# A hybrid attention and RWKV-7 layer on 8 cores: thirteen early weight loads issued one per half-tile state update

### Which function is being tuned?

```python
h = rms_norm(x, attn_norm_g[l])
z = h @ w_in[l]                                   # (1024, 2560)
attn_out = sliding_window_attention(q, ka, va, attn_sinks[l])
zs = zr + (zr_prev - zr) * rwkv_mu[l]
rwkv_out = rwkv7_time_mix(...)                    # S = S*w + (S a) b + v k, token by token
x = x + jnp.concatenate([attn_out, rwkv_out], axis=-1) @ w_out[l]
h = rms_norm(x, mlp_norm_g[l])
x = x + jnp.square(jax.nn.relu(h @ w_up[l])) @ w_down[l]
return rms_norm(x, final_norm_g)
```

### What was edited?

SyncE's list of loads ended with the remaining units and then all 16 early pieces (`len(SLOTS)` is 16), each as soon as its buffer was free. Now only the first three pieces (`SOON`) are issued so; before each of the other thirteen SyncE waits for one more state update. What follows in SyncE's order, the load of the core's own x among it, comes after them. No other engine's work is changed.

```diff
@@ -249,6 +249,10 @@
 TURN = 3
+SOON = 3
...
@@ -612,8 +616,12 @@
                 sp.dma_start(dst[:], src).then_inc(consts_in, 16)
-            for q in range(3, N_IN + len(SLOTS)):
+            for q in range(3, N_IN + SOON):
                 load_w(q)
+
+            for i in range(len(SLOTS) - SOON):
+                sp.wait_ge(done["state"], i + 1)
+                load_w(N_IN + SOON + i)
 
             wait_full(sp, "tr_v", OWN)
```

### What did one profiled run look like?

One profiled execution on the slowest core, in us unless ns is written; L12 is line 12 of the kernel. 1 busy time (PEld: TensorE's weight loads), 2 busy tenths in 40 slices (PEclk: granted clock), 3 DMA queues, 4 the chain that ended last, 5 costly groups with the idle time before them and its releaser, 6 DMA issues.

```text
span 447.5 us, 15016 instructions; the slowest of 8 cores (441.4 to 447.5 us)
## 1 busy us (share of the span) xinstructions
PE 415.6 (93%) x6554; PEld 356.4 (80%) x6554; DVE 318.9 (71%) x501; ACT 246.6 (55%) x410; POOL 166.6 (37%) x182
## 2 busy tenths in 40 slices
PE   6999999999999969999888899899998999999993
PEld 5787888888999868888778787778887788888882
DVE  1972945544698566777758585786489899999993
ACT  4941000000536164768666666657735888787871
POOL 3836886322377462737455462740210000000000
PEclk9799999999999998999999999999999999999998
DMA  7987112112164760000000000010146999999901
GB/s 226 325 292 241 47 29 69 51 43 53 40 189 131 248 190 5 4 4 5 3 5 5 4 4 4 4 51 3 50 142 194 260 314 348 349 308 325 368 26 47
DMA packets 16049, 56.05 MB, mean 125 GB/s; under 512 B 2160, under 2 KB 2160, under 8 KB 15984
## 3 DMA queue, kind: packets, MB, share of 16 engines
q1 hardware_dynamic: 15984, 55.09, 38.6%
HBM read 54.56 MB, written 0.52 MB: 123 GB/s over the span
## 4 chain that ended last, share of the span: by engine, by line
PE 57%; issue 26%; ACT 6%; DVE 5%; POOL 3%; DMA 1%; POOLq 0%; SPq 0%; ACTq 0%; DVEq 0%
PE bank L1615 18%; PE bank L1562 16%; PE bank L1539 5%; PE chain L1567 4%; PE bank L1534 3%; PE chain L1874 2%; POOL rn L1023 2%; PE chain L1858 2%; PE chain L1848 2%; ACT GX L638 1%; ACT VU L638 1%; DVE w_lo L1226 1%; DVE h_lo L1142 1%; PE chain L1562 1%; DMA w_raw<-in_w_units 1%
## 5 line engine op out<-in xcount | busy, mean ns | idle before, releaser
L1226 DVE TENSOR_TENSOR w_lo<-w_raw,w_hi 128x1024 fp32r<-128x1024 f32 x72 | 85.4, 1223 | 4.2 <-ACT w_hi L638 1.4
L638 ACT ACTIVATE w_hi<-w_raw 128x1024 fp32r<-128x1024 f32 x72 | 75.4, 1061 | 15.4 <-PE bank L1934 9.0
L638 ACT ACTIVATE wu_hi<-w_raw 128x1024 fp32r<-128x1024 f32 x20 | 20.9, 1056 | 79.8 <-PE bank L1562 58.9
L939 POOL TENSOR_TENSOR wu_lo<-w_raw,wu_hi 128x512 fp32r<-128x512 f32 (+1 forms) x20 | 43.4, 2172 | 56.0 <-ACT wu_hi L638 55.8
L638 ACT ACTIVATE GX<-bank 128x512 f32<-128x512 f32 (+1 forms) x80 | 39.9, 551 | 20.2 <-PE bank L1615 20.1
L1226 DVE TENSOR_TENSOR ET<-bank,level 128x256 f32<-128x256 f32 x80 | 30.0, 416 | 28.1 <-PE bank L1615 28.0
L1002 POOL TENSOR_TENSOR ss<-ss,neg_half 128x1 f32<-128x1 f32 (+1 forms) x3 | 2.8, 927 | 110.5 <-DVE ss L1517 92.1
L1615 PE MATMUL bank<-ET,GX 64*64 64x64 f32 x1280 | 32.8, 224 | 4.1 <-ACT GX L638 1.8
L1615 PE MATMUL bank<-GX,ET 64*64 64x128 f32 (+1 forms) x1024 | 33.5, 260 | 2.5 <-issue 1.5
L1615 PEld LDWEIGHTS bank<-ET,GX 64*64 64x64 f32 x1280 | 29.0, 137 | 7.3 <-ACT GX L638 4.2
L1180 DVE TENSOR_TENSOR z_tmp<-bank,rs1b 128x512 f32<-128x512 f32 x17 | 11.0, 687 | 31.4 <-PE bank L1562 31.4
(11 more groups left out here) (252 smaller groups left out, 1054.3 us busy)
## 6 DMA issues: line engine op xcount, KB each, us to landing
w_raw<-in_w_rest SPq DMA_DIRECT2D x72, 512.0 KB, 8.6
w_raw<-in_w_units SPq DMA_DIRECT2D x20, 512.0 KB, 8.7
xs<-in_x_t SPq DMA_DIRECT2D x8, 512.0 KB, 11.1
x<-in_x_own SPq DMA_DIRECT2D x1, 512.0 KB, 3.7
gf_s<-in_g_final SPq DMA_DIRECT2D x1, 512.0 KB, 6.8
out<-y_out SPq DMA_DIRECT2D x2, 256.0 KB, 2.2
w2a_s<-in_w2a SPq DMA_DIRECT2D x1, 256.0 KB, 15.2
g_s<-in_g SPq DMA_DIRECT2D x1, 256.0 KB, 16.9
```

Of the source, the lines that this page charges most:

```text
L638: return nc.scalar.activation(o, i, f, **kw)
L939: G.tensor_tensor(flat(wu_lo[n % UNIT_RING][:])[:, c], w_raw[n % RAW][:, c], flat(wu_hi[n % UNIT_RING][:])[:, c].bitcast(F32), ALU.subtrac ...
L1226: return V.tensor_tensor(o, a, b, op)
```

### What were the times without the change?

| | before |
|---|---|
| median of 3 runs | 449.66 us (448.53 to 449.68) |
| profiled execution, its own time | 449.18 us |
| its span on the slowest core (core 2) | 447.5 us |
| spans of the eight cores | 446.4, 443.2, 447.5, 441.4, 446.5, 442.1, 443.2, 441.5 us |
| TensorE matmul, weight load busy | 415.6, 356.4 us |
| VectorE, ScalarE, GpSimd busy | 318.9, 246.6, 166.6 us |
| DMA | 56.05 MB, mean 125 GB/s |

### Faster or slower?

Slower: a run takes 1.1% more time than it did.

| | before | after |
|---|---|---|
| median | 449.67 us | 453.97 us |
| ratio, 95% interval | | 1.0107 [1.0061, 1.0154] |
| profiled execution, its own time | 449.18 us | 453.25 us |
| its span, slowest core (core 2 in both) | 447.5 us | 451.5 us |
| spans of the eight cores | 441.4 to 447.5 | 446.5 to 451.5 |

What follows compares the result with a forecast made beforehand. The prediction took TensorE to bound both the projection's end and the state loop. From 449.7 us it took off 4.4 gained and added 1.3 lost, giving about 446.6 us, between 443.0 and 450.8.

Steps and rivals of the forecast that it cites:

- The step that the burst at the projection's end costs the slow cores: Projection's end: the burst of loads costs slow cores 2.9 us of wait and perhaps 1.5 of clock, 4.4 us removable.
- The reading of "issue" as late instructions: Projection's end, core 0: its 2.9 us wait is instructions arriving late behind weight data; the idle engine then loses clock.
- the term for what comes back: State loop: loads fill nearly 40% of its time, giving short delays, 1 to 1.5 us in all on the worst core.
- The reason given for the small term: State loop: one load in flight instead of several means only short delays, 1 to 1.5 us in all.
- The step that no weight comes too late: After the loads: pieces used first are issued first; the thirteenth update is done tens of us before its piece's use.
- The strongest way to the other side: State loop: some core suffers a 2.9 us instruction wait with clock loss twice, about 454 us; chance of slower 0.18.

### Why was the prediction wrong?

The forecast was 446.6 us, from 4.4 us gained and 1.3 us lost; measured were 453.97. The main cause of the loss: a 512 KB weight load in the state loop holds back the 16 KB block of instructions that TensorE needs next, and where the block comes too late TensorE stands still until it has it. In the loop TensorE uses up a block every 4.0 us (32 blocks in 128 us), and a load lands in about 4 us, so nearly each of the twelve loads between the first and the thirteenth update meets one. On the slowest core TensorE's waits for nothing that the profile shows rose from 5.9 to 12.6 us. Over the variants, from the first to the thirteenth update, means of the eight cores of one execution each:

```
                                                    time   TensorE's waits for "issue", us
before the change                                  120.6    4.0
thirteen loads moved behind the thirteenth update  121.5    4.2
a quarter of each load (128 KB) in the loop        122.7    5.7
one load after every second update                 125.1    6.8
one load after each update (the change)            127.4   10.1
all thirteen in one burst behind the first update  133.7   12.8
```

Of the change's 6.8 us, 6.1 are these waits. On five of the eight cores the clock also fell to half after such stops, seven times in all, for about 3.4 us each (granted 0.50 on core 4 from 211.5 to 214.5 us); at half clock that is 1.7 us of full-clock time each, or at most 1.5 us a core on the mean. Before the change it did not fall in this part on any core.

- The step that the burst at the projection's end costs the slow cores a 2.9 us stop and some clock, 4.4 us in all, was right in kind: the stop was gone, and core 0's clock between 160 and 170 us went from 0.83 to 1.00. The first update came 4.6 us earlier on core 2 and 5.2 on core 4. That 4.4 fits the slowest core so well is partly luck: it was worked out on core 0, which gained only 2.8, while core 2 lost its time in two stops of 0.9 and 1.8 us and a fall of the clock. It was never a gain of all cores: cores 5 and 7 reached the first update 0.8 and 1.0 us later, and the mean gained 1.9 us.
- The reading of "issue" as late instructions was right. After the stop at 208.13 us TensorE resumed 2.4 us behind its block's packet, in the middle of four equal weight loads; the stop of before on core 0 ended 2.6 us behind its block.
- The step that failed is the term for what comes back: "short delays, 1 to 1.5 us in all on the worst core". It was 8.7 us there, 6.8 on the mean of cores. I had the loads' share of the loop's time, nearly 40%, but not how often a block of instructions comes, though the profile's line on the instruction queue has it. With a block each 4.0 us and a load of the same length, the question was not whether a load meets a block but how much it delays it: 0.5 us a load on the mean of cores, and single stops of up to 2.6 us. A load of 128 KB in the same place cost 0.1 us.
- The reason given for the small term, that one load in flight delays less than several, held and was not enough. All thirteen issued behind the first update stopped TensorE for up to 5.3 us at a time and made that part of the loop 133.7 us, against 127.4 spread. But the burst of before did not lie in the loop. It lay where TensorE's instructions are longer: in 120 to 175 us core 0 got blocks at 126.00, 142.00, 152.75, 160.00, 164.00, 168.25 and 172.50, up to 16 us apart, so few of them met the sixteen loads. Taking thirteen loads out of that place gained 1.9 us on the mean of cores; in the loop twelve of them cost 6.8 us.
- The step that no weight comes too late held. From the last update to the end core 2 took 124.2 us before and after.
- The strongest way to the other side, that late instructions stop TensorE twice for 2.9 us inside the loop with a loss of clock each time, had the right cause and time (about 454 us, measured 453.97), and too low a chance, 0.18. That its time came out so closely is luck, since its shape was another: not two stops of 2.9 us, each with a loss of clock, but seven of 0.8 to 2.5 us on core 2, with one fall of the clock. Core 2 by stretch after the change, then before (PE, PEld, DVE, ACT, POOL busy, clock, DMA share, GB/s):

```profile
210.00:227.50 17.50, 15.91 (x515) 14.31 (x518) 11.35 (x29) 10.80 (x23) 8.39 (x9) 0.90 0.11 34
```

```profile
210.00:227.50 17.50, 15.55 (x512) 13.47 (x514) 13.11 (x33) 11.35 (x25) 9.23 (x9) 1.00 0.02 4
```

The stop of 2.49 us ended at 210.62 us; in the 17.5 us behind 210 the mean clock was 0.90, that is part of them at the lower of the two levels (1.2 of 2.4 GHz), which takes another 1.75 us (17.5 x 0.10) of full-clock time.

What stays open: the 0.9 us by which the loop without loads (121.5 us) was still longer than before (120.6), and why six loads cost 0.6 us each and twelve 0.5. How a weight load delays a block's packet (its place among the weights' packets on a DMA engine, or something behind it) was not tried; that the packet comes late is shown by its times.

### What carries over to other kernels?

A bulk load has a price for TensorE even where no data are waited for: count how often the instruction queue brings a block in each stage, and put bulk loads where blocks are far apart (long matmuls), not where many small matmuls use one up in the time that a load takes. Inside such a dense stage spreading a burst helps: 5.9 us lost instead of 12.2 against the same stage without loads. Against a burst in the stage of long instructions it lost here. The sign in this kernel was a wait of TensorE for "issue" of over 1 us: in the state loop there was none while no weight load was in flight.

### What did the runs show of the hardware?

- In the state loop after the change, each of the 42 stops of over 0.8 us ended 2.2 to 3.2 us behind the start of an instruction block's packet and 1.2 to 1.6 us behind its end. With a block every 4.0 us there is then little room: on core 2 blocks that came 5.6, 6.2, 5.5 and 5.6 us behind the one before, that is 1.5 to 2.2 us late, ended in stops of 1.0, 2.5, 1.8 and 1.8 us.
- With thirteen loads queued behind the first state update, blocks came 7 to 10 us apart on core 4 and the longest stop of any core was 5.3 us; with one in flight the longest of any core was 2.6 us.
- The Trainium skill ("Runtime: NRT & Kernel Launch", section "Instruction fetch mechanics") states an instruction memory of 128 KiB, 2048 instructions, for TensorE. If all of it were filled ahead, an estimate from that size is eight blocks, some 32 us of this loop at 4.0 us each; the stops after blocks 1.5 to 6 us late show that here no such reserve was, and the measurement decides.
- In the burst's place a stop and its block lie further apart: with all thirteen loads behind the first update TensorE resumed up to 4.2 us behind the start of a packet, but still 1.0 to 1.6 us behind its end.
- Moving a burst to the last two updates stretched them from 23.9 to 32.6 us and left the clock at 0.62 for 10 us on one core.
